# A hybrid decoder block on eight cores: head weights spread in stage 0, all gates made in the attention, four gate places in the merge

### What is the reference?

```python
h = rmsnorm(x, norm1_g)                                   # x: (4, 2048, 2048)
q, k, v, q_i, k_i, w_i, u_b, v_b, g_a, g_b = split(h @ w_in)
# indexer: per query, 16 small heads weighted by w_i choose 256 keys
score = einsum('bqhs,bqh->bqs', relu(einsum('bqhd,bsd->bqhs', q_i, k_i)), w_i) * idx_scale
sel   = top_k(where(causal, score, -inf), 256)
out_a = sparse_attention(q, k, v, sel, rel_bias)          # 8 heads of 128
out_b = gelu(u_b) * (w_spatial_tril @ rmsnorm(gelu(v_b)) + b_spatial)
merged = sigmoid(g_a) * (out_a @ w_proj_a) + sigmoid(g_b) * (out_b @ w_proj_b)
x = x + merged @ w_out
h = rmsnorm(x, norm2_g)
x = x + (silu(h @ w_ffn_gate) * (h @ w_ffn_up)) @ w_ffn_down
```

### Which lines change?

The load of the constants and the spread of the head weights move from behind stage 0 into its list, in three pieces: constants before the token weights, the split in three bf16 parts after them, the spread after the indexer's keys. All eight gate pairs (`NG = 8`, before 7) are made in the attention's filler; the first pair stands between the second half of K and that of V, staged in a part of V's room. In the merge no gate is computed; gates read back have four places (before two), of which two lie in h's room, and pairs 0 to 3 are requested before or at the start of the merge. Residual rows are requested 512 columns at a time for all eight row tiles.

```diff
@@ stage 0
+        def w2_load():
+            B_w2.absorb((B_gb,))
+            dma_sp(m4p, c_m4, (), (B_m4, B_w2))
+            dve('copy', (B_c, B_w2), (B_w2,), out=sel, ...)
+        def w2_parts():
...
+        def w2_spread():
...
         D0.add(0.1, ki_dup)
+        D0.add(0, w2_load)
         for tt in range(8):
             wi_unit(tt)
+        D0.add(0, w2_parts)
         for hx in (HO0, HO1, HT0, HT1):
             ki_unit(D0, kib, hx)
+        D0.add(0.8, w2_spread)
@@ the attention's filler
+        NG = 8
+        def gblocks(c2s):
+            return [(g, c2, wblock(w_in, (6224 if g == 0 else 8272) + 256 * c2, 256)) for c2 in c2s for g in range(2)]
+        gab0 = gblocks(range(1))
         vb2 = [wblock(w_in, 2048 + 256 * b, 256) for b in range(4)]
-        NG = 7
-        gab = [(g, c2, wblock(w_in, (6224 if g == 0 else 8272) + 256 * c2, 256)) for c2 in range(NG) for g in range(2)]
+        gab = gblocks(range(1, NG))
         D0.run()
-        dma_pool(m4p, c_m4, (), (B_m4, B_w2))
-        dve('copy', (B_c, B_w2), (B_w2,), out=sel, ...)
...
-            P.op('pe', spread, (B_w2,), (PS[pi],), cost=0.8)
...
         def v1_ones():
-            B_V[1].absorb((B_acc[2],))
+            B_V[1].absorb((B_acc[2],) + tuple(B_gst0))
@@ between the late K units and the mark 'k', at which the filler is held
+        GST0 = [R(80 + 2 * i, 2 * KB, F32) for i in range(4)]
+        B_gst0 = [Buf('gst0', after=xdone) for _ in range(4)]
+        for (g, c2, blk) in gab0:
+            for cc in range(2):
+                for n in range(2):
+                    gate_unit(g, c2, blk, cc, n)
         DD.mark('k')
         DD.hold = 'k'
@@ the merge
-        place3 = {c2: i % 2 for i, c2 in enumerate(order3)}
+        place3 = {c2: i if i < 4 else i % 2 for i, c2 in enumerate(order3)}
-        GL = ... for i in range(2)]
+        GL = ... for o in (159.5, 175.5, 127.5, 143.5)]
         def merged_bufs():
             L3['mg'] = [Buf(after=B_gv) for _ in range(2)]
+            for i in (2, 3):
+                L3['gl'][i] = [[[Buf(after=B_h[0:2]) for _ in range(2)] for _ in range(2)] for _ in range(2)]
+                gl_load(order3[i])
-        D3.q.insert(late_at, (0, lambda: (late_bufs(), gl_load(order3[1]))))
+        D3.q.insert(late_at, (0, lambda: (late_bufs(), gl_load(order3[0]), gl_load(order3[1]))))
-                    if si < 2:
-                        D3.add(0.15, lambda z=zi: sgu_z(z, 1))
-                        zi += 1
+                    if si < 1:
+                        for _ in range(2):
+                            D3.add(0.15, lambda z=zi: sgu_z(z, 1))
+                            zi += 1
-            if si == 2:
-                D3.add(0, lambda: (x1_bufs((4, 5), B_vn), x1_load(0, (4, 5)), x1_load(1, (4, 5)), x1_load(2, (4, 5)),
-                                   x1_load(3, (4, 5))))
             if s[0] == 'b':
-                j = order3.index(c2) + 2
-                if j < 8 and order3[j] < NG:
+                j = {0: 4, 1: 5, 4: 6, 5: 7}.get(order3.index(c2))
+                if j is not None:
                     D3.add(0, lambda j=j: gl_load(order3[j]))
-            if s == 'h7':
-                D3.add(0, lambda: (x1_bufs(range(4), B_h[0:2]), x1_load(0, range(4))))
+                if order3.index(c2) == 5:
+                    D3.add(0, lambda: (x1_bufs(range(4), B_h[0:2] + list(gl_all(2) + gl_all(3))), x1_load(0, range(4)),
+                                       x1_bufs((4, 5), B_vn), x1_load(0, (4, 5))))
-        late_x = (0, 1, 2, 3, 6, 7)
+        late_x = range(8)
```

More of the change, by code:

```diff
@@ L723, in wi_unit @@
                  lambda pi: psb[pi][:, 0:16], (B_h[n],), cons, 0.12)
+        B_w2, B_m4 = Buf(), Buf()
+        sel = R(191.5, 2 * KB, BF16, "p (g h q) -> p g h q", g=8, h=8)
+        w3 = [R(193.5 + 0.25 * i, 256) for i in range(3)]
+        wr = R(194.25, 512, F32)
+        m4p = R(194.75, 1088, F32)
+        wsum = R(196, 2 * KB, F32)
+        wt_ = wtok.rearrange("p t h -> p (t h)")
+        def w2_load():
+            B_w2.absorb((B_gb,))
+            dma_sp(m4p, c_m4, (), (B_m4, B_w2))
+            dve('copy', (B_c, B_w2), (B_w2,), out=sel,
+                in_=ident.rearrange("p (g q) -> p g q", g=8).unsqueeze(2).broadcast_to([128, 8, 8, 16]))
@@ new lines, in w2_parts, with spread @@
+        def w2_parts():
+            dve('copy', (B_wt, B_w2), (B_w2,), out=w3[0], in_=wt_)
+            dve('tt', (B_wt, B_w2), (B_w2,), out=wr, in0=wt_, in1=w3[0], op=ALU.subtract)
+            dve('copy', (B_w2,), (B_w2,), out=w3[1], in_=wr)
+            dve('tt', (B_w2,), (B_w2,), out=wr, in0=wr, in1=w3[1], op=ALU.subtract)
+            dve('copy', (B_w2,), (B_w2,), out=w3[2], in_=wr)
+        def w2_spread():
+            for half in range(2):
+                pi = (5, 6)[half]
+                def spread(e, half=half, pi=pi):
+                    ins = None
+                    for g in range(4):
+                        for j in range(3):
+                            ins = e.matmul(psb[pi][:, 128 * g:128 * g + 128],
+                                           sel[:, 4 * half + g, :, :].rearrange("p h q -> p (h q)"), w3[j],
+                                           start=(j == 0), stop=(j == 2))
+                    return ins
+                P.op('pe', spread, (B_w2,), (PS[pi],), cost=0.8)
+            for half in range(2):
+                pi = (5, 6)[half]
+                dve('tt', (PS[pi], B_w2), (B_w2,), out=wsum.rearrange("p (x h) -> p x h", h=16),
+                    in0=psb[pi].rearrange("p (x h) -> p x h", h=16),
+                    in1=m4p[:, 256:272].unsqueeze(1).broadcast_to([128, 32, 16]), op=ALU.mult)
+                dve('red', (B_w2,), (B_sw,), out=absw[:, 4 * half:4 * half + 4, :, :].rearrange("p g t a -> p (g t a)"),
+                    in_=wsum.rearrange("p (x h a) -> p x a h", h=8, a=2), axis=AX.X, op=ALU.add)
+            act(sgnw, absw, AF.Sign, (B_sw,), (B_sw,))
+            dve('tt', (B_sw,), (B_sw,), out=absw, in0=absw, in1=sgnw, op=ALU.mult)
+            dve('copy', (B_w2, B_wt), (B_wt,), out=mask4.rearrange("p g c -> p (g c)"), in_=m4p[:, 0:256])
@@ L803, in build, with gate_unit, cons @@
                     k_unit(DD, kb2[b], b, cc, hx)
+        GST0 = [R(80 + 2 * i, 2 * KB, F32) for i in range(4)]
+        B_gst0 = [Buf('gst0', after=xdone) for _ in range(4)]
+        B_G = {}
+        def gate_unit(g, c2, blk, cc, n):
+            def cons(pi):
+                if c2 == 0:
+                    t_, b_ = GST0, B_gst0
+                else:
+                    t_, b_ = GST, B_gst
+                    if B_gst[0] is None:
+                        for i in range(4):
+                            B_gst[i] = Buf('gst', after=(B_h[HT1],))
+                i = gst_n[0] % 4
+                gst_n[0] += 1
+                act(t_[i], psb[pi], AF.Tanh, (PS[pi],), (b_[i],), scale=0.5)
+                B_G[g, c2, cc, n] = Buf()
+                dma_sp(Gscr[g, 2 * c2 + cc, n], t_[i], (b_[i],), (B_G[g, c2, cc, n],))
+            fm_unit(DD, blk, cc, lambda c: hX[n][:, c, :], B_h[n], cons)
+        gst_n = [0]
+        for (g, c2, blk) in gab0:
+            for cc in range(2):
+                for n in range(2):
+                    gate_unit(g, c2, blk, cc, n)
         DD.mark('k')
@@ L813, in build @@
         B_gst = [None] * 4
[L814 to L827, removed]
         for (g, c2, blk) in gab:
@@ L1301, in sgu_z @@
                 in0=ztmp[gh].rearrange("p (g t) -> p g t", g=4), in1=uv, op=ALU.mult)
-        GL = [[[[R(159.5 + 16 * i + 8 * g + 4 * cc + 2 * n, 2 * KB, F32) for n in range(2)] for cc in range(2)]
-               for g in range(2)] for i in range(2)]
+        GL = [[[[R(o + 8 * g + 4 * cc + 2 * n, 2 * KB, F32) for n in range(2)] for cc in range(2)]
+               for g in range(2)] for o in (159.5, 175.5, 127.5, 143.5)]
         m1t = [[R(191.5 + 8 * i + 2 * j, 2 * KB, F32) for j in range(4)] for i in range(2)]
@@ L1311, in late_bufs @@
             L3['gl'] = [[[[Buf(after=old_g) for _ in range(2)] for _ in range(2)] for _ in range(2)] for _ in range(2)]
+            L3['gl'] += [None, None]
             L3['m1'] = [[Buf(after=(B_dg, B_sq, B_rs, B_wf) + tuple(B_pt) + (B_oat,)) for _ in range(4)]
@@ L1335, in cons @@
             def cons(pi):
-                dve('stt', (PS[pi], L3['gl'][i][0][cc][n]), (L3['m1'][i][cc * 2 + n],), out=m1t[i][cc * 2 + n],
+                dve('stt', (PS[pi], L3['gl'][i][0][cc][n]), (L3['m1'][i % 2][cc * 2 + n],), out=m1t[i % 2][cc * 2 + n],
                     in0=GL[i][0][cc][n], scalar=1.0, in1=psb[pi], op0=ALU.add, op1=ALU.mult)
@@ L1347, in cons @@
                 dve('stt', (PS[pi], Bg), (Bg,), out=gl, in0=gl, scalar=1.0, in1=psb[pi], op0=ALU.add, op1=ALU.mult)
-                dve('tt', (Bg, L3['m1'][i][cc * 2 + n]), (L3['mg'][n],),
-                    out=mergedT[:, 2 * c2 + cc, n * 512:(n + 1) * 512], in0=gl, in1=m1t[i][cc * 2 + n], op=ALU.add)
+                dve('tt', (Bg, L3['m1'][i % 2][cc * 2 + n]), (L3['mg'][n],),
```

(3 more changed lines are left out.)

### Where does the old version spend its time?

The page is one execution under the profiler, slowest core; times in us unless marked ns, Lnnn a source line. Parts: engine busy times, 40 slices in busy tenths (PEclk is TensorE's granted clock), DMA queues, the critical chain, the costliest instruction groups (busy, mean ns, idle before and its releaser), DMA issues.

```text
span 2202.8 us, 36223 instructions; the slowest of 8 cores (2178.3 to 2202.8 us)
## 1 busy us (share of the span) xinstructions
PE 2069.9 (94%) x13650; PEld 1223.6 (56%) x13650; DVE 754.0 (34%) x1450; ACT 581.4 (26%) x1012; POOL 233.9 (11%) x273
## 2 busy tenths in 40 slices
PE   3899988879999997997997999999999999999999
PEld 3754433348435465843456854444588744444888
DVE  2333206877867876132651431111111111111111
ACT  3455414666666653410000230000000000000000
POOL 1000010000000000101110011111111111111110
PEclk8999998979999998998998999999999999999999
DMA  9895452405564655546999165555566755555675
GB/s 209 188 167 93 72 76 41 58 20 83 102 113 102 111 111 131 78 58 124 230 204 150 21 77 77 77 77 77 65 80 73 91 77 77 77 77 65 107 112 120
DMA packets 313691, 217.50 MB, mean 99 GB/s; under 512 B 17328, under 2 KB 288048, under 8 KB 311216
## 3 DMA queue, kind: packets, MB, share of 16 engines
q0 software_dynamic: 272976, 137.22, 50.6%
q1 hardware_dynamic: 40544, 77.96, 11.1%
HBM read 326.14 MB, written 27.79 MB: 161 GB/s over the span
## 4 chain that ended last, share of the span: by engine, by line
PE 86%; DMA 5%; DVE 4%; ACT 2%; issue 2%; another core or an unknown queue 0%; DVEq 0%; POOL 0%; ACTq 0%; POOLq 0%; SPq 0%
PE ps L310 65%; PE ps L1506 14%; DVE arena L285 2%; ACT arena L265 2%; PE ps L930 2%; DMA arena<-w_out 2%; PE ps L1042 2%; PE ps L914 2%; PE ps L1077 1%; DMA arena<-w_in 1%; DVE arena L286 1%; DVE arena L284 1%; DMA arena<-w_pb 1%; PE ps L478 1%; PE ps L499 0%
## 5 line engine op out<-in xcount | busy, mean ns | idle before, releaser
L310 PE MATMUL ps<-arena 128*128 128x512 bf16 (+2 forms) x8384 | 1574.6, 346 | 51.0 <-DMA arena<-w_pb 15.6
L310 PEld LDWEIGHTS ps<-arena 128*128 128x128 bf16 x8384 | 807.6, 99 | 764.4 <-issue 92.3
L265 ACT ACTIVATE arena<-ps 128x512 f32<-128x512 f32 (+5 forms) x450 | 260.8, 582 | 1126.5 <-PE ps L310 982.1
L1506 PE MATMUL ps<-arena 128*128 128x256 bf16 x2816 | 307.9, 273 | 3.3 <-DVE arena L284 2.6
L1506 PEld LDWEIGHTS ps<-arena 128*128 128x128 bf16 x2816 | 275.3, 98 | 36.3 <-issue 4.5
L284 DVE TENSOR_TENSOR arena<-ps,arena 128x512 bf16<-128x512 f32 (+2 forms) x130 | 85.6, 658 | 586.5 <-PE ps L310 540.2
L265 ACT ACTIVATE arena<-ps,arena 128x512 bf16<-128x512 f32 (+1 forms) x388 | 223.4, 655 | 50.8 <-PE ps L930 38.6
L304 POOL DMA_DIRECT2D arena<-w_in x98 | 86.0, 887 | 882.7 <-PE ps L310 544.6
L285 DVE TENSOR_SCALAR_CACHE_REDUCE arena<-arena 128x512 bf16<-128x512 f32 (+6 forms) x112 | 172.6, 1541 | 5.6
L265 ACT ACTIVATE arena<-arena 128x2048 bf16<-128x2048 f32 (+4 forms) x135 | 97.2, 721 | 259.6 <-PE ps L310 220.3
L284 DVE TENSOR_TENSOR arena<-arena 128x512 bf16<-128x512 bf16 (+8 forms) x313 | 126.2, 430 | 70.1 <-ACT arena L265 30.0
(11 more groups left out here) (43 smaller groups left out, 411.6 us busy)
## 6 DMA issues: line engine op xcount, KB each, us to landing
arena<-w_in POOLq DMA_DIRECT2D x96, 512.0 KB, 8.6
arena<-w_gate POOLq DMA_DIRECT2D x44, 512.0 KB, 7.8
arena<-w_up POOLq DMA_DIRECT2D x44, 512.0 KB, 7.4
arena<-x_perm SPq DMA_DIRECT2D x16, 1024.0 KB, 9.8
arena<-w_down POOLq DMA_DIRECT2D x32, 512.0 KB, 8.5
gscr<-arena SPq DMA_DIRECT2D x56, 256.0 KB, 2.7
arena<-gscr SPq DMA_DIRECT2D x56, 256.0 KB, 8.5
arena<-x_perm SPq DMA_DIRECT2D x32, 256.0 KB, 13.3
```

What stands on the lines that cost most here:

```text
L265: return P.op('act', lambda e: e.activation(out=out, in_=in_, func=func, **kw), reads, writes, cost=0.2 + 0.9e-3 * n)
L310: ins = e.matmul(out, pairs[i][0], pairs[i][1], start=(i == 0), stop=(i == n - 1))
L1506: ins = e.matmul(psb[tt][:, 0:256], aT[:, f0 + c, tt * 128:(tt + 1) * 128], slot[:, c, 0:256], start=(f0 + c == 0), stop=(f0 + c == 21))
```

### How long did it take before?

| what | before |
|---|---|
| time, median of the runs | 2197.43 us (lowest 2195.71) |
| the profiled execution: its time, its span | 2204.41 us, 2202.8 us |
| TensorE (PE) busy | 2069.9 us, 94% |
| VectorE (DVE) busy | 754.0 us, 34% |
| ScalarE (ACT) busy | 581.4 us, 26% |
| chain that ended last, share of PE, DMA, DVE | 86%, 5%, 4% |
| moved by DMA | 217.50 MB, mean 99 GB/s |

### What was predicted before the run?

Bounds: a serial spread chain before the attention, VectorE early in the attention, TensorE in the merge once fed, with DMA rings saturated. 13 + 2 + 27.6 - 3 + 6, about 45 us, gave 2152 us, range 2135 to 2182.

### Faster or slower?

The edit saved 2.4% of the run time.

The changed kernel takes 2148.57 us (median; 2144.2 at the lowest) against 2199.94 us for the kernel before in the same runs: a ratio of 0.9758, 95% interval 0.9732 to 0.9784. Executions in which the cores of one die ran at a lower clock than the others are left out of the ratios, and stage lengths of a profile with such a die are read from the cores of the other. The profiled execution took 2149.56 us, its slowest core spans 2148.0 us.

The account below looks back on a forecast made before the run.

Parts of the forecast that it names:

- The spread: Between stage 0 and attention: the head weights' spread moves under stage-0 projections, about 13 us off the path, 2 from clock.
- The pair leaves the merge: In the merge: the last gate pair, 8 units of 16 matmuls at 216 ns, goes, saving 27.6 us.
- The attention takes the units for 3 us net: In the attention, ahead of V: idle, reduced-clock TensorE takes as many units for 3 us net, VectorE still setting the pace.
- Of the 29.6 us of waits in merge and output projection only 6 us go: Waits on projection and output weights: fewer loads, but 4.2 MB of gates requested at the start, so only 6 us go.
- The residual rows move to where the output projection has DMA to spare: Most residual row loads leave the merge for the output projection, where 1200 to 1250 us moved only 41 GB/s.
- The way in which the time was to come out slower: Attention stretched 27.6 us by TensorE's order, merge waits doubled by early gate loads: about 2212 us; slower by over 2% 0.05.

### Why was the prediction right?

The main cause of the measured outcome is the last gate pair: one of the eight pairs was computed in the merge, where it lay on the path, and is now filler in the attention, where it took the place of idle time and of work at half clock (TensorE's idle time there fell from 36.6 to 22.9 us, its busy time at half clock from 30.0 to 8.5 us). With that pair alone put back, in the merge's old order, the kernel took 2186.65 us, so 38 of the 51 us were gone: the merge took 164.1 us instead of 119.8, while the attention stayed at 528.7 us (529.4 with the pair in it) and TensorE waited 34.5 us instead of 9.2 for the last tile's mask, which VectorE's bisection makes. The second cause is the spread of the head weights: put back alone, it cost 17.0 us of the attention's start and took the kernel from 2148.57 to 2163.85 us.

The forecast was 2152 us, as a sum of five terms that make 45.6 us of gain; the time was 2148.57 us.

- *The spread: 13 us of wait and 2 us of clock, together 15.* Right, and 1.7 us too small: stage 0 became 16.7 us shorter. The wait was 12.9 us in the trace before, and from 322 to 342 us the clock granted to TensorE was 0.60 before and 1.00 after.
- *The pair leaves the merge: 27.6 us.* Right for its matmuls: with the pair put back TensorE was busy 29.3 us longer in the merge, 27.3 us without the part that more work at half clock adds.
- *The attention takes the units for 3 us net, its pace staying VectorE's.* The size is right, 2.4 us; the reason holds in part. The idle time and the low clock ahead of V did take in most of the pair, some 20 of 27.6 us. But VectorE alone doesn't set the pace there: the chain that ended last, from 430 to 480 us of the kernel before, runs 40% through TensorE, 21% through ScalarE and 21% through VectorE, and with the pair there the next tile's bisection began 7.3 us later than with the pair behind V. VectorE sets the attention's end, as the unchanged length without the last pair shows. Nor is the place all it hangs on. With the pair behind V instead, the stretch ahead of V was idle again (TensorE busy 25.39 of 40 us at 0.66 of the clock) and the kernel took 2151.05 us all the same, since the bisection of the last tile leaves room as well. From the attention's start to the merge's the place ahead of V is worth about 5 us.
- *Of the 29.6 us of waits in merge and output projection only 6 us go.* The mechanism was right and the size too small. I feared the 4.2 MB of gates requested at the merge's start; with two gate places instead of four, and so without these early requests, the merge was no shorter (123.9 us, 119.8 with four). The merge became 39.4 us shorter and the stage ahead of it 2.5 us longer, together 9.3 us more than the matmuls' 27.6, where 6 were forecast. The pair's two weight blocks had been a load of their own: put back without matmuls they cost one wait of 17.6 us and made the merge 16.2 us longer. Without them TensorE's wait for projection weights went from 15.6 to 2.6 us on the slowest core. In return 6.4 us of waits for the gMLP's spatial products came in, since these are now bunched ahead of fewer units; the forecast had no term for this, and the 2.5 us are its first part.
- *The residual rows move to where the output projection has DMA to spare.* The output projection has DMA to spare only late: in the changed kernel the DMA share is over 1 from 1100 to 1160 us and 0.32 from 1160 to 1190 us. The move gives nothing that was measured: with the rows of two row tiles requested early again the kernel took 2146.93 us. The slowest core's wait for output weights fell from 14.0 to 2.0 us, but the stage's length over the cores didn't change (118.6 and 119.0 us). It was 124.0 us both with the pair's loads put back alone and with two gate places, so it does hang on what is loaded in the merge; why was not traced.

The terms measured by stage, -16.7, +2.4, +2.5, -39.4 and nothing behind, add up to 51.2 us, where 45.6 were forecast: 1.7 us from the spread, 0.6 from the attention and 3.3 from the waits. That the time was missed by only 3.4 us is in part luck: the forecast started from 2197.43 us, and the kernel before took 2199.94 us beside the changed one. The way in which the time was to come out slower, that TensorE's own order stretches the attention by 27.6 us while early gate loads double the merge's waits, did not come about in either half.

On the clock: from 410 to 450 us TensorE ran at a mean grant of 0.66 with the pair behind V, when it was idle over a third of the time, and at 1.00 in the changed kernel, where gates kept it busy for 39.35 of 40 us. The Trainium skill, page "TensorE: Matmul & The Clock Gate", section "Part 1: The HAM clock gate", says that idle TensorE falls to 1.2 GHz and that activity brings 2.4 GHz back; the traces agree, with the records showing just two levels in the attention, half and full clock. These runs don't show what the faster clock alone is worth: the one at the low clock also had less work in that stretch, and its attention was no longer (527.1 us, 529.4 changed).

### What carries over to other kernels?

Before moving work into another stage's gaps, look for the engine whose chain ends that stage: if the engine that gets the work has a long wait on it there, the work is free up to about the length of that wait (here 34.5 us, of which the last pair filled 25). Elsewhere it is free only as far as it replaces idle time: ahead of V some 20 of 27.6 us were. Price a moved piece by its loads too, not only by its matmuls: here two weight blocks alone cost 16 us, at the point where the stage was starved. A serial chain of small operations between two stages costs its whole length, and starting it under the stage before gives that back (here 15 us for a wait of 12.9).

### What did the runs show of the hardware?

A store to memory can hold up an engine that never reads it. In the changed kernel the staging room of the first gates lies in V's room, so the memset of V's ones (L812) is made to wait for the last of those stores, and what stands behind it on VectorE waits too (L265 is the helper of ScalarE's operations, L310 that of TensorE's). The waits from 440 to 470 us, and then the chain that ended last in that stretch (start us, us, what):

```profile
DVE arena L812 <- DMA gscr<-arena: 8.2, 1, 8.2
ACT arena L265 <- DVE arena L812: 5.6, 1, 5.6
...
PE ps L310 <- ACT arena L265: 2.5, 1, 2.5
```

```profile
453.05 5.08 DMA gscr<-arena
...
458.28 0.18 DVE arena L812
```

A 256 KB store, 3.3 us from issue to landing in the median, took 5.08 us on the chain here, and VectorE, ScalarE and TensorE stood for 8.2, 5.6 and 2.5 us behind it. What this costs the attention was not measured alone: with the pair behind V the wait is gone, but so are the gates ahead of V.
